# PEER routing order and the weighting of one-hots in a two-layer diffusion trunk on one core

## Chip, cores and metric

The kernel runs on one core of one Trainium2 chip, in fp32. The metric is the device time of one execution in microseconds. The median of three runs of the kernel before is 4514.6 us (4512.26 to 4514.82).

## The reference, cut to what matters

Two layers, each an attention or scan mixer followed by a PEER channel mixer, over 512 latent and 256 context tokens of width 1024. The change touches PEER alone. In PEER every token scores 2 x 128 sub-keys in each of 8 heads, takes the 16 best of each half, the 16 best of their 256 sums, and so picks 8 x 16 = 128 of 16384 experts. Each expert is a row `u` and a row `v`.

```python
def _peer(x, w_q, sub_keys, u, v):
    def one(xb):
        qh = (xb @ w_q).reshape(PEER_TOKENS, PEER_HEADS, 2, PEER_HALF)
        s = jnp.einsum('thpd,hpnd->thpn', qh, sub_keys).astype(jnp.float32)
        s1, i1 = lax.top_k(s[:, :, 0], PEER_TOPK)
        s2, i2 = lax.top_k(s[:, :, 1], PEER_TOPK)
        cand = (s1[..., :, None] + s2[..., None, :]).reshape(PEER_TOKENS, PEER_HEADS, PEER_TOPK * PEER_TOPK)
        sc, ci = lax.top_k(cand, PEER_TOPK)
        e = jnp.take_along_axis(i1, ci // PEER_TOPK, axis=-1) * PEER_N_KEYS + \
            jnp.take_along_axis(i2, ci % PEER_TOPK, axis=-1)
        gate = jax.nn.softmax(sc, axis=-1)
        ue, ve = u[e], v[e]
        act = jax.nn.gelu(jnp.einsum('thkd,td->thk', ue, xb).astype(jnp.float32), approximate=False)
        return jnp.einsum('thk,thkd->td', (gate * act).astype(ve.dtype), ve)
```

Layer 0 mixes 768 tokens (6 tiles of 128), layer 1 only the 512 latent ones (4 tiles).

## The kernel before

The kernel is written by hand: for each engine a list of instructions in a fixed order, joined by semaphores. `PeerPlan` (from L1394) splits the tiles of a layer in two kinds.

**Gathered tiles** (`GT`: 3 in layer 0, 2 in layer 1) fetch the rows of their picks. Pool issues one indirect DMA for each of the 128 picks of a tile (`issue`, L1626), every one with 128 rows of `u` and `v`, 8 KB each, into a ring of 6 slots, later 8. VectorE forms the dot product with the token (`dot`, L2008), ACT makes the gelu and multiplies it by the gate (`weigh`, L1706 and L1708), VectorE adds the weighted row (`add_pick`, L1980).

**Dense tiles** (`DT`: 3 and 2) go through all experts instead. In 128 blocks of 128 experts, TensorE multiplies a `uT` block with the tokens (`score_block`, L2158), ACT takes the gelu (L1740), Pool multiplies by G (`weigh_block`, L1644), TensorE multiplies with the `v` block (`value_block`, L2167). G is the matrix of gates, zero where an expert isn't picked.

G is built ahead of the blocks (`build_G`, L2148), from one-hot matrices, four tokens a step, 32 steps a tile. VectorE compares a ramp with the two halves of the picked index, which gives `hotA` and `hotB` (`hot`, L1961 and L1964), Pool multiplies `hotA` by the gates (`weighted_hot`, L1634), TensorE multiplies the two, four matmuls a step, ACT moves the result into `pieces` (`move_G`, L1733), and SyncE stores every fourth step to DRAM (`gd`, L1582). Three buffers of one-hots (`HOTS`) and four PSUM banks lie between them. `load_G` (L1556) brings 1/16 of G back at a time. The part for blocks 0 to 7 lies over the sub-keys `skT` and the queries `qT`, the one for 8 to 15 over the query weights.

Ahead of that stands the routing. A pass (`score_pass`) forms the queries of a set of tiles (`queries`, L2106) with 16 chunks of the query weights, which SyncE loads through three buffers (L1563), and then their scores against the keys (`key_scores`, L2119); ACT moves both out of PSUM (L1689, L1696). A unit is what fills one PSUM bank: four chunks for one tile, two for two tiles, one for three. VectorE searches the scores (`search`), then routes a tile in 13 steps: candidates and their best 16 (0 to 5), softmax input and decoding (6 to 12), with an exponential on ACT between them (`gate_exp`, L1700).

The order in layer 0: output projection, residual and norm of the tiles (`mixed_out`, L2079; `add_mixed`, `normalise`, whose last instruction at L1822 raises `fn`), the transpose `turn_f` (L2090). Pass 0 is the first gathered tile alone, after three tiles are normed; its routing runs between the norms of the others, and its first six gathers go out at once. Pass 1 holds the three dense tiles, pass 2 the two remaining gathered ones. VectorE routes two dense tiles, the hots of tile 0 follow, then the third dense routing, then the hots of tiles 1 and 2. The searches of pass 2 and the routings of the other gathered tiles lie inside the block loop. Layer 1 is alike with two dense tiles in pass 1 and one gathered tile in pass 2.

`upto(j)` ties the picks to the blocks: by block j, (j + 1)/122 of them are summed. In the loop Pool's queue holds, in turn, `weigh_block(j)` and the gathers for which a slot will be free.

Of the kernel before, what the change touches and what calls it, by code (L numbers as in the profile page):

```python
# [21 lines left out]
P = 128  # L22
D = 1024
DC = D // P
# [22 lines left out]
PICKS = PH * TOPK  # L47
# [1346 lines left out]
class PeerPlan:  # L1394


    def __init__(self, layer):
# [4 lines left out]
        self.SEQ = [self.GT[0]] + self.DT + self.GT[:0:-1]  # L1402
        self.passes = [[0], list(range(1, 1 + self.nd)), list(range(1 + self.nd, self.nt))]
        self.units = [(p, m, 4 // len(self.passes[p])) for p in range(3)
                      for m in range(0, 2 * PH, 4 // len(self.passes[p]))]
        self.first = [[u[0] for u in self.units].index(p) for p in range(3)] + [len(self.units)]
# [13 lines left out]
    def pos(self, g):  # L1420
        return 0 if g == 0 else self.nt - g
# [6 lines left out]
def peer(core, layer):  # L1428
# [13 lines left out]
    SEARCH2 = first[3] - first[2]  # L1442
    CAND2 = [0, 2 * SEARCH2, 44]
    EXP_BLOCK = [0, CAND2[1] + 7, CAND2[2] + 7]

    upto = plan.upto

    with ExitStack() as ctx:
# [13 lines left out]
        scm = work[:, 9216:10240].rearrange("p (a x) -> p a x", a=2)  # L1462
        pieces = work[:, 10368:14464].rearrange("p (a j t) -> p a j t", a=2, t=16)
        wqb = work[:, 10368:13440].rearrange("p (a c n) -> p a c n", a=3, c=DC)
        fTo = work[:, 14464:16512].rearrange("p (c t) -> p c t", c=DC)
        GC = 8 * nd * P
        G = (work[:, 0:GC], work[:, 10368:10368 + GC])
        hb = work[:, 13440:14464]
        W = work[:, 14464:14464 + 3 * nd * P].rearrange("p (a n) -> p a n", a=3)
        acc = (sb("acc", [P, D]), work[:, 15616:16640])  # L1470
        hold = h[:].rearrange("p i d -> p (i d)")
# [12 lines left out]
        pk = sb("pk", [P, 3, PICKS])  # L1484
# [36 lines left out]

        def unit_scores(n):

            if units[n][0] < 2:
                x = scm[:, n % 2, :]
            else:
                x = sc2[:, n - first[2], :]
            return x[:, 0:units[n][2] * unit_tiles(n) * KEYS]

        @block.sync  # L1530
        def _(sp):
# [78 lines left out]
        def _(pool):  # L1610
# [39 lines left out]
            pool.wait_ge(S["mixed"], nt)  # L1650
            issue(0)
            for d in range(nd):
                for q in range(32):
                    weighted_hot(d, q)
            pool.wait_ge(S["G"], 32 * nd)
# [6 lines left out]
        def _(act):  # L1662
# [8 lines left out]
            def move_f(pos):  # L1671
                act.wait_ge(S["tr"], pos + 1)
                if 1 <= pos <= nd:
                    dst = fTD[:, :, (pos - 1) * P:pos * P]
                else:
                    at = 0 if pos == 0 else (pos - 1 - nd) * P
                    dst = fTo[:, :, at:at + P]
# [13 lines left out]
            def move_s(n):  # L1691
                act.wait_ge(S["s"], n + 1)
                if 2 <= n < first[2]:
# [31 lines left out]

            def move_G(d, q):
# [14 lines left out]

            root(0)
# [4 lines left out]
            for n in range(first[1] + 1):  # L1747
# [639 lines left out]
```

## Time and profile before

| | us |
|---|---|
| median of 3 runs | 4514.6 |
| the profiled execution, as timed | 4517.24 |
| its span in the profile | 4515.4 |
| TensorE busy | 3861.9 (86%) |
| VectorE busy | 3208.8 (71%) |
| Pool busy | 1843.0 (41%) |
| ACT busy | 956.0 (21%) |

The page splits the span in 40 slices of about 113 us and prints a digit for each, the busy share in tenths. Layer 0's PEER block loop takes slices 13 to 24, layer 1's slices 31 to 39. A busy TensorE need not be at its peak, since ends of matmuls are modelled, and each fp32 matmul leaves two records. Times "from ... to" below are microseconds from the span's start.

### The profile page before, as it was taken

The numbers are of one execution on the slowest core, as the hardware profiler recorded it, in microseconds if no ns is written. First come the engines' busy times: TensorE is split into PE (matmuls) and PEld (weight loads), VectorE is DVE, ScalarE is ACT, GpSimd is POOL, SyncE is SP. The second block draws the span as 40 slices with busy tenths as digits, with TensorE's granted clock in tenths as the row PEclk, the third lists the DMA queues.
The fourth block names the chain that finished last, engine by engine and source line by source line (L and its number), as shares of the span: only waits on it lengthen the run. The fifth ranks groups of instructions, "written<-read, shape, count | busy, mean of one in ns | idle before, by whom it ended". The sixth has DMA issues, their size and how long they took to land. (4 is left out here: it accounts for less than half of the span.)

```text
span 4515.4 us, 44793 instructions
## 1 busy us (share of the span) xinstructions
PE 3861.9 (86%) x15617; PEld 2556.1 (57%) x15617; DVE 3208.8 (71%) x5492; ACT 956.0 (21%) x2696; POOL 1843.0 (41%) x1285
## 2 busy tenths in 40 slices
PE   6985689898579999899999996888957889889887
PEld 4875667556454445454444443676856556556554
DVE  5868678376998997797777772053899976667663
ACT  2324422111221111121111112231122111111111
POOL 4226357000464555465555541210045444444441
PEclk7997899999789999999999998989988999999998
DMA  3110056533239999999999991202535999999995
GB/s 127 61 43 1 1 175 207 180 146 127 84 131 366 407 419 414 413 410 419 415 418 417 413 405 56 91 1 95 200 128 226 417 417 419 416 415 417 420 417 208
DMA packets 343679, 1189.70 MB, mean 263 GB/s; under 512 B 24160, under 2 KB 163616, under 8 KB 256416
## 3 DMA queue, kind: packets, MB, share of 16 engines
q0 software_dynamic: 92160, 671.13, 35.6%
q1 hardware_dynamic: 247552, 502.08, 30.0%
q10 hardware_dynamic: 3744, 13.63, 0.8%
q8 instruction: 126, 2.06, 0.2%
q14 instruction: 97, 0.79, 0.0%
HBM read 1135.27 MB, written 51.48 MB: 263 GB/s over the span
## 5 line engine op out<-in xcount | busy, mean ns | idle before, releaser
L2167 PE MATMUL peer_bank<-h,peer_work 128*128 128x512 f32 x2560 | 1199.9, 617 | 187.1 <-POOL peer_work L1644 187.0
L1626 POOL DMA_INDIRECT ring<-in_uv,peer_idx x508 | 729.1, 1435 | 840.8 <-DVE peer_idx L1942 440.9
L2167 PEld LDWEIGHTS peer_bank<-h,peer_work 128*128 128x128 f32 x2560 | 505.1, 199 | 763.9 <-issue 537.3
L2008 DVE CUSTOM_DVE_ANT_0 ring<-ring,peer_fb 128x1024 f32<-128x1024 f32 x508 | 660.2, 1300 | 30.5 <-DMA ring<-in_uv,peer_idx 29.1
L1644 POOL TENSOR_TENSOR peer_work<-ring,peer_work 128x384 f32<-128x384 f32 (+1 forms) x256 | 254.4, 994 | 794.5 <-ACT ring L1740 432.3
L2158 PE MATMUL peer_bank<-peer_fTD,peer_work 128*128 128x384 f32 (+1 forms) x2048 | 572.1, 432 | 0.0
L2158 PE MATMUL peer_bank<-peer_fTD,h 128*128 128x384 f32 (+1 forms) x2048 | 571.8, 433 | 0.0
L1980 DVE SCALAR_TENSOR_TENSOR peer_acc<-ring,peer_wts,peer_acc 128x1024 f32<-128x1024 f32 x313 | 424.6, 1357 | 204.8 <-ACT peer_wts L1708 204.6
L2158 PEld LDWEIGHTS peer_bank<-peer_fTD,peer_work 128*128 128x128 f32 x2048 | 389.1, 190 | 203.8 <-issue 61.9
L2158 PEld LDWEIGHTS peer_bank<-peer_fTD,h 128*128 128x128 f32 x2048 | 389.0, 190 | 201.5 <-issue 59.3
L1740 ACT ACTIVATE ring<-peer_bank 128x384 f32<-128x384 f32 (+1 forms) x256 | 111.7, 437 | 1426.5 <-PE peer_bank L2158 1424.2
L1980 DVE SCALAR_TENSOR_TENSOR peer_work<-ring,peer_wts,peer_work 128x1024 f32<-128x1024 f32 x191 | 261.9, 1371 | 206.0 <-ACT peer_wts L1708 205.9
L1634 POOL TENSOR_TENSOR peer_work<-peer_work,peer_pT 128x512 f32<-128x512 f32 x160 | 227.2, 1420 | 364.0 <-DVE peer_work L1961 364.0
L2148 PE MATMUL peer_bank<-peer_work 128*128 128x128 f32 x1280 | 233.1, 339 | 96.9 <-POOL peer_work L1634 95.3
L2148 PEld LDWEIGHTS peer_bank<-peer_work 128*128 128x128 f32 x1280 | 199.3, 238 | 131.3 <-POOL peer_work L1634 131.3
L1706 ACT ACTIVATE peer_acts<-peer_dots 128x1 f32<-128x1 f32 x640 | 125.4, 196 | 580.6 <-DVE peer_dots L2008 579.1
L1961 DVE TENSOR_TENSOR peer_work<-peer_iota,peer_pT 128x512 f32<-128x512 f32 x160 | 241.0, 1506 | 0.0
L1626 POOL DMA_INDIRECT peer_work<-in_uv,peer_idx x132 | 196.4, 1488 | 82.6 <-DVE peer_acc L1980 32.0
L1708 ACT ACTIVATE peer_wts<-peer_acts,peer_gate 128x1 f32<-128x1 f32 x640 | 188.4, 294 | 20.8
L137 POOL TENSOR_TENSOR proj_wL<-proj_wf,proj_wH 128x1024 fp32r<-128x1024 f32 x38 | 95.7, 2521 | 200.6 <-DVE proj_wH L133 200.6
L137 POOL TENSOR_TENSOR att_adalow<-att_ada,att_adahigh 128x1280 fp32r<-128x1280 f32 x40 | 147.3, 3681 | 73.2 <-DVE att_adahigh L133 73.2
L2008 DVE CUSTOM_DVE_ANT_0 peer_work<-peer_work,peer_fb 128x1024 f32<-128x1024 f32 x132 | 169.0, 1280 | 7.2 <-DMA peer_work<-in_uv,peer_idx 6.9
(277 smaller groups left out, 5077.5 us busy)
## 6 DMA issues: line engine op xcount, KB each, us to landing
h<-in_vb SPq DMA_DIRECT2D x256, 512.0 KB, 9.0
h<-in_uT SPq DMA_DIRECT2D x128, 512.0 KB, 9.6
peer_work<-in_uT SPq DMA_DIRECT2D x128, 512.0 KB, 8.0
peer_work<-in_wqm SPq DMA_DIRECT2D x96, 512.0 KB, 4.2
att_ada<-in_ada_w SPq DMA_DIRECT2D x40, 1024.0 KB, 5.0
gd<-peer_work SPq DMA_DIRECT2D x40, 1024.0 KB, 3.8
peer_work<-gd SPq DMA_DIRECT2D x16, 1536.0 KB, 32.7
peer_work<-gd SPq DMA_DIRECT2D x16, 1024.0 KB, 27.0
```

The source lines that it names most:

```text
L137: return engine.tensor_tensor(low.bitcast(F32R), x, high, ALU.subtract)
L1626: nc.gpsimd.indirect_dma_start(ring[plan.slot[p]], None, core.dram[f"uv{layer}"], bass.IndirectOffsetOnAxis(ap=idx[:, g % 2, k:k + 1], axi ...
L1634: nc.gpsimd.tensor_tensor(hotA[:, n % HOTS], hotA[:, n % HOTS], pT[:, d % 2, 2, 4 * q:4 * q + 4].unsqueeze(2).to_broadcast([P, 4, P]), ALU ...
L1644: nc.gpsimd.tensor_tensor(W[:, j % 3, :].rearrange("p (e t) -> p e t", t=16), gelus[:, j % 4, :].rearrange("p (e t) -> p e t", t=16), g, A ...
L1706: nc.scalar.activation(acts[:, g % 2, k:k + 1], dots[:, g % 2, k:k + 1], ACT.Gelu).then_inc(S["act"], 1)
L1708: nc.scalar.activation(wts[:, g % 2, k:k + 1], acts[:, g % 2, k:k + 1], ACT.Copy, scale=gate[:, g % 2, k:k + 1]).then_inc(S["w"], 1)
L1961: nc.vector.tensor_tensor(hotA[:, n % HOTS], iota128.unsqueeze(1).to_broadcast([P, 4, P]), pT[:, d % 2, 0, 4 * q:4 * q + 4].unsqueeze(2).t ...
L1980: nc.vector.scalar_tensor_tensor(out=a, in0=v, scalar=wts[:, g % 2, k:k + 1], in1=a, op0=ALU.mult, op1=ALU.add).then_inc(S["acc"], 1)
L2008: nc.vector.tensor_tensor_reduce(u, u, fb[g % 2][:], 1.0, 0.0, ALU.mult, ALU.add, dots[:, g % 2, k:k + 1]).then_inc(S["dot"], 1)
L2148: last = nc.tensor.matmul(bank[:, n % 4, :].rearrange("p (j t) -> p t j", t=4)[:, t, :], hotA[:, n % HOTS, t, :], hotB[:, n % HOTS, t, :], ...
L2158: last = nc.tensor.matmul(bank_s(j)[:, 0:nd * P], u[:, c, :], fTD[:, c, :], start=(c == 0), stop=(c == DC - 1))
L2167: last = nc.tensor.matmul(bank[:, 2 * d + half, :], W[:, j % 3, d * P:(d + 1) * P], v_slot[j % 4][:, half * 512:half * 512 + 512], start=( ...
```

## The change

Four edits, all in PEER:

- The order of the tiles (`SEQ`) becomes dense tiles first, then the first gathered tile, then the others. Every dense tile and the first gathered one gets a pass of its own over the 16 chunks; the others share the last pass. `CHUNKS` is 80 in layer 0 and 64 in layer 1, where 48 were loaded.
- All dense tiles are routed before the first hot. The search and routing of the first gathered tile come after the last hot, and with them the first gathers. Its scores wait in `sc0`, in the ring.
- In layer 0 two of the eight units of the last pass stay before `build_G`; the other six, and in layer 1 all four, come after it. `load_G(0)` now waits for all scores.
- `weighted_hot` moves from Pool to ACT, as four activations per step, each with a scale per partition. ACT runs one weighting ahead of `move_G`.

Buffers move to make room (`pieces` and `sc0` in `core.ring`, `pk` doubled, `fTg` in `acc[0]`). The diff, cut:

```diff
-        self.SEQ = [self.GT[0]] + self.DT + self.GT[:0:-1]
-        self.passes = [[0], list(range(1, 1 + self.nd)), list(range(1 + self.nd, self.nt))]
+        self.SEQ = self.DT + [self.GT[0]] + self.GT[:0:-1]
+        self.passes = [[p] for p in range(self.nd + 1)] + [list(range(self.nd + 1, self.nt))]
+        self.ahead = 2 if layer == 0 else 0
...
+    REST = first[nd + 1]
+    CHUNKS = 16 * (nd + 2)
+    CHUNKS_AHEAD = min(CHUNKS, plan.chunks_done(REST + plan.ahead - 1) + 3)
...
@@ sync
-            for x in range(48):
+            for x in range(CHUNKS_AHEAD):
+                load_wq(x)
...
+            for x in range(CHUNKS_AHEAD, CHUNKS):
+                load_wq(x)
             for i in range(2):
                 sp.wait_ge(s_piece[i], 16 * (NE // 2))
+            sp.wait_ge(S["s"], NU)
+            load_G(0)
             sp.wait_ge(S["G"], 32 * nd)
-            load_G(0)
             load_u(2)
             load_u(3)
+            sp.wait_ge(S["q"], CHUNKS)
             load_G(1)
...
@@ gpsimd
-            def weighted_hot(d, q):
-                n = 32 * d + q
-                pool.wait_ge(S["eqA"], n + 1)
-                nc.gpsimd.tensor_tensor(hotA[:, n % HOTS], hotA[:, n % HOTS],
-                                        pT[:, d % 2, 2, 4 * q:4 * q + 4].unsqueeze(2).to_broadcast([P, 4, P]),
-                                        ALU.mult).then_inc(S["hotA"], 1)
...
+            pool.wait_ge(S["G"], 32 * nd)
+            for i in range(2):
+                pool.wait_ge(s_piece[i], 16 * (NE // 2))
             issue(0)
...
@@ scalar
+            def weighted_hot(n):
+                d, q = divmod(n, 32)
+                act.wait_ge(S["eqA"], n + 1)
+                for t in range(4):
+                    at = 4 * q + t
+                    last = nc.scalar.activation(hotA[:, n % HOTS, t, :], hotA[:, n % HOTS, t, :], ACT.Copy,
+                                                scale=pT[:, d % 2, 2, at:at + 1])
+                last.then_inc(S["hotA"], 1)
...
+            move_units(REST, REST + plan.ahead)
+            weighted_hot(0)
             for d in range(nd):
                 for q in range(32):
+                    if d == 1 and q == 31 and nd == 3:
+                        move_picks(2)
+                    if 32 * d + q + 1 < 32 * nd:
+                        weighted_hot(32 * d + q + 1)
                     move_G(d, q)
+            move_units(REST + plan.ahead, NU)
+            gate_exp(nd, gate[:, 0])
...
@@ vector
+            for d in range(1, nd):
+                search_pass(d)
+                for step in range(13):
+                    route_dense(d, step)
             for d in range(nd):
                 for q in range(32):
                     hot(d, q)
+            search_pass(nd)
+            for step in range(13):
+                route_gathered(0, 0, nd, step)
...
@@ tensor
+            turn_f(nt - 1)
+            score_units(first[1], first[2])
+            turn_picks(0, first[2])
+            for p in range(2, nd + 1):
+                score_units(first[p], first[p + 1])
+            turn_picks(1, first[nd + 1])
+            if plan.ahead:
+                score_units(REST, REST + plan.ahead)
...
+            pe.wait_ge(S["pT"], nd)
+            score_units(REST + plan.ahead, NU)
             pe.wait_ge(S["sc"], NU)
             score_block(0)
```

## Rows read from the trace of the kernel before

**Rows 1.** Stretches: us; busy us of PE, PEld, DVE, ACT, POOL; clock, DMA, GB/s.

```profile
1380.00:1520.00 140.00, 140.00 (x382) 72.39 (x381) 131.10 (x309) 25.30 (x93) 77.47 (x53) 1.00 0.99 398
1520.00:2700.00 1180.00, 1118.03 (x2973) 570.92 (x2972) 925.08 (x1244) 206.94 (x787) 638.16 (x443) 0.98 1.02 415
...
3560.00:4440.00 880.00, 766.29 (x2559) 495.67 (x2558) 587.22 (x727) 135.39 (x563) 382.52 (x332) 0.93 1.02 417
```

**Rows 2.** Order of time, end of layer 0's loop: start, us, engine, line.

```profile
2773.76 1.23 DVE L1995 TENSOR_TENSOR h<-peer_acc,peer_work 128x1024 f32<-128x1024 f32 x1 [54.23 <-PE peer_bank L2167]
```

**Rows 3.** Order of time, before layer 0's first value block.

```profile
1361.81 1.21 DVE L2008 CUSTOM_DVE_ANT_0 ring<-ring,peer_fb 128x1024 f32<-128x1024 f32 x1
...
1363.41 0.37 SPq L1556 DMA_DIRECT2D peer_work<-gd  x1
...
1374.43 2.05 PE L2167 MATMUL peer_bank<-h,peer_work 128*128 128x512 f32 x2 [5.20 <-POOL peer_work L1644]
```

**Rows 4.** Order of time, before layer 1's loop, SyncE's queue.

```profile
3456.35 0.37 SPq L1556 DMA_DIRECT2D peer_work<-gd  x1
```

**Rows 5.** Stretches, columns as in rows 1: a mixer stage; building G.

```profile
520.00:560.00 40.00, 27.11 (x206) 23.94 (x204) 15.94 (x25) 14.84 (x24) 0.81 (x1) 0.95 0.00 1
1230.00:1355.00 125.00, 87.53 (x491) 74.69 (x490) 125.00 (x123) 36.44 (x61) 86.75 (x62) 0.84 0.30 126
```

**Rows 6.** Order of time, first steps of building G in layer 0.

```profile
1134.00 0.68 DVE L1961 TENSOR_TENSOR peer_work<-peer_iota,peer_pT 128x512 f32<-128x512 f32 x1
...
1134.77 1.41 POOL L1634 TENSOR_TENSOR peer_work<-peer_work,peer_pT 128x512 f32<-128x512 f32 x1 [145.66 <-DVE peer_work L1961]
...
1135.21 1.53 DVE L1961 TENSOR_TENSOR peer_work<-peer_iota,peer_pT 128x512 f32<-128x512 f32 x1
...
1142.38 1.16 PE L2148 MATMUL peer_bank<-peer_work 128*128 128x128 f32 x8 [0.89 <-POOL peer_work L1634]
...
1148.53 3.21 PE L2148 MATMUL peer_bank<-peer_work 128*128 128x128 f32 x16 [0.21 <-POOL peer_work L1634]
```

**Rows 7.** ACT's groups by shape: count, busy us, mean ns, idle before.

```profile
L1708 ACT ACTIVATE peer_wts<-peer_acts,peer_gate 128x1 f32<-128x1 f32 x640 | 188.4, 294 | 20.8
L1706 ACT ACTIVATE peer_acts<-peer_dots 128x1 f32<-128x1 f32 x640 | 125.4, 196 | 580.6 <-DVE peer_dots L2008 579.1 <-issue 1.1
...
L452 ACT ACTIVATE proj_aT<-proj_pt,modc 128x128 f32<-128x128 f32 x48 | 17.3, 474 | 1.7 <-PE proj_pt L634 1.7
...
L1700 ACT ACTIVATE peer_pk<-peer_pk 128x128 f32<-128x128 f32 x5 | 1.5, 309 | 10.5 <-DVE peer_pk L1894 10.3
```

**Rows 8.** Order of time, VectorE: the last fn of each layer.

```profile
964.72 1.22 DVE L1822 TENSOR_TENSOR peer_fb<-peer_fb,peer_work 128x1024 f32<-128x1024 f32 x1
...
3202.43 1.22 DVE L1822 TENSOR_TENSOR peer_fb<-peer_fb,peer_work 128x1024 f32<-128x1024 f32 x1
```

**Rows 9.** Order of time, TensorE: queries of one one-tile unit.

```profile
879.85 9.04 PE L2106 MATMUL peer_bank<-peer_work 128*128 128x128 f32 x64 [3.27 <-DMA peer_work<-in_wqm]
```

**Rows 10.** Order of time, VectorE: search of four lists, repeated.

```profile
3221.60 0.87 DVE L1834 MAX8 peer_top<-peer_work 128x8 f32<-128x128 f32 x4
...
3226.67 0.87 DVE L1834 MAX8 peer_top<-peer_work 128x8 f32<-128x128 f32 x4
```

**Rows 11.** Order of time, Pool: around the third dense routing.

```profile
1227.32 1.42 POOL L1634 TENSOR_TENSOR peer_work<-peer_work,peer_pT 128x512 f32<-128x512 f32 x1 [27.67 <-DVE peer_work L1961]
```

**Rows 12.** Order of time, TensorE: queries of two-tile units.

```profile
1097.78 7.07 PE L2106 MATMUL peer_bank<-peer_work 128*128 128x256 f32 x32
...
1105.58 7.07 PE L2106 MATMUL peer_bank<-peer_work 128*128 128x256 f32 x32
```

**Rows 13.** Order of time, Pool: first gather; first product, layer 1.

```profile
981.79 1.11 POOL L1626 DMA_INDIRECT ring<-in_uv,peer_idx  x1 [180.79 <-DVE peer_idx L1942]
...
3318.79 1.42 POOL L1634 TENSOR_TENSOR peer_work<-peer_work,peer_pT 128x512 f32<-128x512 f32 x1 [92.22 <-DVE peer_work L1961]
```

**Rows 14.** The page's part 3, the gathers' queue: packets, MB, share.

```profile
q0 software_dynamic: 92160, 671.13, 35.6%
```

More of the change, by code:

```diff
@@ L1401, in __init__ @@
         self.ng, self.nd = len(self.GT), len(self.DT)
-        self.SEQ = [self.GT[0]] + self.DT + self.GT[:0:-1]
-        self.passes = [[0], list(range(1, 1 + self.nd)), list(range(1 + self.nd, self.nt))]
-        self.units = [(p, m, 4 // len(self.passes[p])) for p in range(3)
+        self.SEQ = self.DT + [self.GT[0]] + self.GT[:0:-1]
+        self.passes = [[p] for p in range(self.nd + 1)] + [list(range(self.nd + 1, self.nt))]
+        self.units = [(p, m, 4 // len(self.passes[p])) for p in range(self.nd + 2)
                       for m in range(0, 2 * PH, 4 // len(self.passes[p]))]
-        self.first = [[u[0] for u in self.units].index(p) for p in range(3)] + [len(self.units)]
+        self.first = [[u[0] for u in self.units].index(p) for p in range(self.nd + 2)] + [len(self.units)]
+        self.ahead = 2 if layer == 0 else 0
         self.homes = [t for t in self.DT + self.GT] + ([4, 5] if layer == 1 else [])
@@ L1418, in upto, with buffer, turned @@
         return min(self.total, self.early + -(-(self.total - self.early) * (j + 1) // 122))
-    def pos(self, g):
-        return 0 if g == 0 else self.nt - g
+    def buffer(self, pos):
+        return pos % 2 if pos < self.nd else (0 if pos == self.nd else 1)
+    def turned(self, pos):
+        return max((p + 1 for p in range(pos) if self.buffer(p) == self.buffer(pos)), default=0)
     def chunks_done(self, n):
@@ L1520, in unit_tiles, with turned_f @@
             return len(plan.passes[units[n][0]])
+        def turned_f(p):
+            return fTD[:, :, p * P:(p + 1) * P] if p < nd else (fTg if p == nd else fTo[:, :, 0:len(plan.passes[p]) * P])
         def unit_scores(n):
-            if units[n][0] < 2:
+            p = units[n][0]
+            if p < nd:
                 x = scm[:, n % 2, :]
+            elif p == nd:
+                x = sc0[:, n - first[nd], :]
             else:
-                x = sc2[:, n - first[2], :]
+                x = sc2[:, n - REST, :]
             return x[:, 0:units[n][2] * unit_tiles(n) * KEYS]
@@ L1692, in move_s @@
                 act.wait_ge(S["s"], n + 1)
-                if 2 <= n < first[2]:
+                if 2 <= n < first[nd]:
                     act.wait_ge(S["found"], n - 1)
@@ L1740, in gelu_block, with move_units @@
                 nc.scalar.activation(gelus[:, j % 4, :], bank_s(j)[:, 0:nd * P], ACT.Gelu).then_inc(S["gelu"], 1)
+            def move_units(lo, hi):
+                for n in range(lo, hi + 1):
+                    if n < hi:
+                        move_q(n)
+                    if n > lo:
+                        move_s(n - 1)
+                    if n == first[2] + 2:
+                        gate_exp(1, pk[:, 1, 2])
             root(0)
@@ L1746, in _ @@
             root(2)
-            for n in range(first[1] + 1):
-                if n < first[1]:
-                    move_q(n)
-                if n > 0:
-                    move_s(n - 1)
+            move_units(first[0], first[1])
             for pos in range(2, nt - 1):
@@ L2022, in _, with search_pass @@
                 normalise(pos)
[L2023 to L2025 removed]
+            def search_pass(p):
+                for n in range(first[p], first[p + 1]):
+                    search(n)
+                found_wait(first[p + 1] - 1)
+            search_pass(0)
             routed = 0
             for pos in range(3, nt):
[L2028 to L2030 removed]
+                for step in range(routed, 7 if pos == nt - 1 else 3 * (pos - 2)):
+                    route_dense(0, step)
+                    routed = step + 1
                 add_mixed(pos)
                 normalise(pos)
[L2033 to L2039 removed]
+            for step in range(routed, 13):
+                route_dense(0, step)
+            for d in range(1, nd):
+                search_pass(d)
+                for step in range(13):
+                    route_dense(d, step)
             for d in range(nd):
@@ L2042, in _ @@
                     hot(d, q)
-                if d == 0 and nd == 3:
-                    route_dense(2)
+            search_pass(nd)
+            for step in range(13):
+                route_gathered(0, 0, nd, step)
             for j in range(NB):
                 if j % 2 == 0 and j // 2 < SEARCH2:
-                    search(first[2] + j // 2)
+                    search(REST + j // 2)
                 for g in range(1, ng):
@@ L2177, in _ @@
             pe.wait_ge(S["skT"], 16)
-            score_pass(0)
+            score_units(first[0], first[1])
             for pos in range(3, nt):
```

140 lines of the change are left out of this document (57 added, 83 removed).

## The prediction, made before the changed kernel ran

> **What bounds the kernel now.** The chain of waits stays inside the final norm and says nothing of the rest, so I went by the 40 slices of the page, then by the busy time of stretches, then by the order of instructions at the seams. The slices show two long stretches, one per layer, with full DMA engines. These are the block loops of PEER: 128 blocks of `u` and `v` for the dense tiles, and with them the gathered picks. From 1520 to 2700 us the DMA share is 1.02 at 415 GB/s, from 3560 to 4440 us 1.02 at 417 GB/s, and VectorE is busy 78% and 67% of the time [rows 1]. The first 140 us of layer 0's loop differ: TensorE has no gap and VectorE works 131 of 140 us, with DMA at 0.99. The last six blocks have no picks, and TensorE alone runs them out: VectorE waits 54.23 us for it [rows 2]. So a loop lasts as long as its bytes, and it ends sooner only if it starts sooner or moves less.
>
> What starts it is the load of G, at 1363.41 in layer 0, with the first value block at 1374.43 [rows 3], and at 3456.35 in layer 1 [rows 4]. Ahead of it one step of building G repeats 96 and 64 times. VectorE sets its pace: 123 operations in 125.00 busy us of 125, two to a step, 2.04 us [rows 5]. The one-hot A takes 1.53 us of that. The very first A, before Pool had anything to do, took 0.68; Pool's multiplication beside it takes 1.41 [rows 6].
>
> **The change part by part.** (a) Gates on ACT. Pool's 160 products go. With Pool silent A should cost 0.68 us as the first one did, B costs the rest of a step today, some 0.6 to 0.7, so VectorE needs about 1.36 us and stops being the bound. ACT gets four copies of 128x128 with a pointer scale beside the move of G. No such copy is in the trace, so I build it: a 128x128 activation in SBUF lasts 309 ns; a pointer scale costs 294 minus 196 = 98 ns more; the 48 activations of line 452 last 474 ns but fill only 17.3 us, 360 ns each, so 0.11 us of each overlaps the next [rows 7]. That is 0.30 us each, 1.19 us for four; with the move of G (128x512, estimated at 0.6 from the same rows by its width, less 0.11) 1.68 us per step. The queue on ACT is weighting n+1, then moving n. Behind the move's wait for TensorE stands the next weighting, and behind that TensorE. Its four matmuls take 1.16 us at full clock and fit under 1.68, but two steps took 3.21 us when the clock was low [rows 6], and the granted clock of the stage is 0.84 [rows 5]. A third of the steps at some 2.05 instead of 1.68 gives 1.80; a clock of 1.0 gives 1.68. Another stretch in which TensorE was busy 27 of 40 us had 0.95 [rows 5]. I take 1.80; the ends are 1.60 (copies overlap more) and 2.23 (four in-place copies that do not overlap, 4 x 0.407 + 0.60).
>
> The Trainium skill, "ScalarE: Activation LUTs", section Rules for kernel authors, gives a multiply to VectorE and not to ScalarE, which speaks against this move. On VectorE a third operation of 0.68 us would make the step 2.04 us, as long as today's, and the whole gain of (a) would be gone; for a stage that VectorE paces the rows speak for ACT, slower as its product is.
>
> (b) Layer 0's order. The head is as before up to the last `fn`, made by 965.9 [rows 8]. Then `turn_f` of the last tile stands ahead of pass 1, so TensorE waits for that `fn`, where it went straight into the three-tile pass at 956: 10 us given away. A one-tile unit takes 9.04 us with its small stalls on weights [rows 9]; four and a tail make 37 us. Three such passes from 967 on, with 1.3 us for turning picks, reach 1079.3. The 32 more weight loads (16 MB) fall where DMA has room, its share there being 0.30 or less [rows 5]. VectorE beside it: the rest of dense 0's routing, 15 us, to 981; search at 5.07 us per four lists, 20.3 per tile [rows 10]; a routing some 27 us, since Pool sat idle 27.67 us over one [rows 11]. Pass 1's search ends at 1010, its routing at 1037, pass 2's search (held till then by the two score buffers) at 1057, the third routing at 1084. TensorE is held by none of it, as pass 3 has score buffers of its own. ACT then does an exponential and the picks (3 us), TensorE two units of the last pass (7.8 us each [rows 12]) to 1098.3, and ACT starts weighting at 1099. Before, Pool started at 1134.77 [rows 6] and stopped 27.67 us for the third routing. The last move of G comes at 1099 + 96 x 1.80 + 3 = 1275.
>
> (c) What moved behind it. TensorE still owes six units, 6 x 7.8 + 1 = 47.8 us, to 1322.8. SP's load of G now waits for all scores too, because it overwrites the keys: 1323 against 1363.41, 40.4 us sooner. VectorE meanwhile searches the first gathered tile (20.3) and routes it (27), but its softmax needs the exponential that ACT has queued behind those units: index at 1326, first gather at 1326.5. Pool has only the block weights behind that, which need G anyway; with an empty ring its `issue` waits for sums that VectorE has not made. (d) The price: six gathers had landed long before (first issue at 981.79 [rows 13]); now they are inside the loop. A pick is 671.13 MB / 640 = 1.049 MB [rows 14]; six are 6.29 MB, at 416 GB/s 15.1 us per layer, all of it in a loop bound by bytes. VectorE also had 12.6 us of head start over the first value block (1361.81 to 1374.43) [rows 3]; now its first pick lands with that block. I charge 2 us per layer, at worst 12.6. Layer 0: -40.4 + 15.1 + 2 = -23.3.
>
> (e) Layer 1. The last `fn` is made by 3203.6 [rows 8]; pass 1 runs 3204.5 to 3241.5, pass 2 3242.8 to 3279.8, with the second routing, to 3274.5, under it. Weighting starts at 3281.2 against Pool's 3318.79 [rows 13]. The last move of G ends at 3281.2 + 64 x 1.80 + 2 = 3398.4. Then comes a whole pass of 37 us: load of G at 3435.2 against 3456.35, -21.2. Search and routing end at 3442, the first gather follows; G and four `u` blocks (4.2 MB, 10 us) fill the DMA till then. -21.2 + 15.1 + 2 = -4.1.
>
> **Sum.** -27.4 us on the profiled execution's own 4517.2 gives 4489.8; that execution lies 2.6 us above the median, so 4487. A step of 0.01 us more costs 1.6 us.
>
> **Rivals.** R1, slower: the step ends on TensorE at its low clock, or on copies that do not overlap, at 2.15 us. 160 x 0.35 = 56 us: 4543. It decides from 1.80 + 27.4/160 = 1.97 us on. For it: the pair of steps of 3.21 us and the clock of 0.84; against it: the step of 1.16 us beside them. The Trainium skill, "TensorE: Matmul & The Clock Gate", section "A second HAM failure mode: psum-queue depth-cycling", has it that short idle gaps between groups of matmuls keep the clock going back and forth; the stage's 0.84 agrees, and the new step keeps a gap. R2, faster: the six picks cost nothing, because TensorE and not bytes paced the loop's first 140 us [rows 1]. -30 us: 4457. Against it: the full DMA afterwards has to carry them. R3, no change: the ring starts empty, VectorE paces the first blocks, and the 12.6 us of head start is lost in each layer: +21 us, 4508. R4: A's 1.53 us has another cause than Pool, the step is 2.2 and the time 4551; the 0.68 us of the first A [rows 6] speaks against it.
>
> **How the numbers follow.** Forecast 0.52 (its own range 4466 to 4504, from 1.68 to 1.90 us per step), R2 0.15, R3 0.14, R1 0.14, R4 0.05. A measurement of this kernel can tell 0.2%, 9 us, from no change. Faster: the forecast, R2 and a little of R3, 0.70; same: the rest of R3, 0.13; slower: R1 and R4, with the far end of R3, 0.17. The range goes 7 us beyond R2 and stops inside R1: 4450 to 4526.
>
> **What would show it.** Right: A at 0.68 us, copies starting every 0.30 us, a step of 1.68 to 1.90; first weighting near 1099 and 3281, loads of G near 1323 and 3435, DMA full from then on. Wrong: a step near 2.1 with ACT waiting for TensorE (R1); a loop no longer than before from the load of G to the last value block (R2), or over 25 us longer (R3); A still at 1.5 (R4).

## The result and the profile after

| | before | after |
|---|---|---|
| device time, median of 4 runs (us) | 4513.43 (4511.91 to 4514.82) | 4446.72 (4441.33 to 4453.44) |
| ratio, 95% interval | | 0.9851 (0.9839 to 0.9864) |
| the profiled execution, as timed | 4517.24 | 4453.44 |
| its span | 4515.4 | 4451.4 |

The kernel became 66.7 us faster. I had put 27.4 us on the change and 4487 us on the result; 4446.7 lies below the end of my range. The profiled execution of the changed kernel is 6.7 us above its median. The two traces differ by 64.0 us, and the points below are read from them.

The page after, parts 1 and 2 in part:

```profile
PE 3835.7 (86%) x16385; PEld 2566.4 (58%) x16385; DVE 3085.2 (69%) x5492; ACT 1123.1 (25%) x3328; POOL 1616.2 (36%) x1125
...
PEclk7997889999999999999999997989999999999998
DMA  3110046547359999999999991203548999999995
```

Pool lost 227 us of work, 160 products of 1.42 us, and ACT gained 167 us for the same multiplications. In slices 11 and 12, where G is built, the clock now has a 9 (7 and 8 before); in slice 10 DMA is at 7 tenths (3 before), with the weights of the added passes.

Building G, by stretches of layer 0 and layer 1 (columns as in [rows 1]; [rows 5] has the stage before):

```profile
1140.00:1200.00 60.00, 42.18 (x294) 35.14 (x292) 47.04 (x73) 60.00 (x183) 0.00 (x0) 1.00 0.39 162
3240.00:3335.00 95.00, 66.56 (x461) 55.64 (x461) 74.67 (x116) 95.00 (x290) 0.00 (x0) 1.00 0.41 170
```

The third and fourth busy columns, VectorE and ACT, have changed places. ACT is now the engine without a gap (60.00 of 60, 95.00 of 95), VectorE works 78% of the time, and the granted clock is 1.00 where it was 0.84. That figure is a mean over the stretch: 1.00 is TensorE's upper level, 2.4 GHz, throughout, and values below 1.00 mean that part of the stretch ran at the lower level, 1.2 GHz. One step in order of time:

```profile
1199.54 0.69 DVE L1991 TENSOR_TENSOR peer_work<-peer_iota,peer_pT 128x512 f32<-128x512 f32 x1 [0.35 <-PE peer_bank L2179]
1199.63 0.79 ACT L1756 ACTIVATE ring<-peer_bank 128x512 f32<-128x512 f32 x1
...
1200.10 1.48 ACT L1745 ACTIVATE peer_work<-peer_work,peer_pT 128x128 f32<-128x128 f32 x4
...
1201.27 0.79 ACT L1756 ACTIVATE ring<-peer_bank 128x512 f32<-128x512 f32 x1
...
1201.64 1.16 PE L2179 MATMUL peer_bank<-peer_work 128*128 128x128 f32 x8 [0.49 <-ACT peer_work L1745]
...
1203.29 1.16 PE L2179 MATMUL peer_bank<-peer_work 128*128 128x128 f32 x8 [0.49 <-ACT peer_work L1745]
```

A is back at 0.69 us with Pool silent, as the first A was [rows 6]. On ACT the move of G begins at 1199.63, the four copies 0.47 us later, the next move 1.17 us after that: 0.29 us a copy, and a step of 1.64 to 1.65 us. TensorE waits 0.49 us of it for ACT.

The seams: SyncE's first load of G, Pool's first gather, TensorE's first value block, and VectorE's wait at the end of the loop, first layer 0, then layer 1.

```profile
1306.02 0.38 SPq L1572 DMA_DIRECT2D peer_work<-gd  x1
1308.86 1.10 POOL L1649 DMA_INDIRECT ring<-in_uv,peer_idx  x1 [503.41 <-DVE peer_idx L1968]
...
1320.31 1.95 PE L2198 MATMUL peer_bank<-h,peer_work 128*128 128x512 f32 x4 [3.10 <-POOL peer_work L1660]
...
2727.07 1.23 DVE L2025 TENSOR_TENSOR h<-peer_acc,peer_work 128x1024 f32<-128x1024 f32 x1 [54.23 <-PE peer_bank L2198]
...
3377.09 0.38 SPq L1572 DMA_DIRECT2D peer_work<-gd  x1
...
4425.78 1.22 DVE L2025 TENSOR_TENSOR h<-peer_work 128x1024 f32<-128x1024 f32 x1 [36.40 <-PE peer_bank L2198]
```

Layer 0's load of G comes at 1306.02 instead of 1363.41 [rows 3], and its loop ends 46.7 us sooner (2727.07 against 2773.76 [rows 2]), so it gave back 10.7 us between the two. Layer 1 ends 64.3 us sooner than in the trace before:

```profile
4490.05 1.23 DVE L1995 TENSOR_TENSOR h<-peer_work 128x1024 f32<-128x1024 f32 x1 [36.40 <-PE peer_bank L2167]
```

Its own part is 17.6 us: 32.6 at the load of G, less 15.0 in its loop. Inside the loops the stretches look much as before (columns as above; compare [rows 1]):

```profile
1320.00:1480.00 160.00, 150.95 (x402) 77.50 (x403) 147.65 (x344) 27.83 (x102) 85.80 (x59) 0.97 1.01 408
1480.00:2600.00 1120.00, 1063.41 (x2827) 542.38 (x2826) 872.40 (x1171) 196.23 (x745) 611.19 (x422) 0.98 1.02 415
3520.00:4380.00 860.00, 755.78 (x2503) 486.98 (x2504) 562.43 (x676) 128.17 (x544) 373.70 (x325) 0.94 1.02 415
```

### The profile page after: what moved, and what is told of

Read it like the earlier page. It is cut to its first block and busy times, and to the rows that moved or that the text cites. A ratio compares the mean times of both kernels' runs of the same rounds, so it can differ in the third digit from the quotient of the medians.

```text
span 4451.4 us, 46833 instructions
## 1 busy us (share of the span) xinstructions
PE 3835.7 (86%) x16385; PEld 2566.4 (58%) x16385; DVE 3085.2 (69%) x5492; ACT 1123.1 (25%) x3328; POOL 1616.2 (36%) x1125
## 3 DMA queue, kind: packets, MB, share of 16 engines
q1 hardware_dynamic: 254464, 527.25, 32.6%
## 5 line engine op out<-in xcount | busy, mean ns | idle before, releaser
L2179 PE MATMUL peer_bank<-peer_work 128*128 128x128 f32 x1280 | 187.6, 291 | 80.7 <-ACT peer_work L1745 80.4
L2179 PEld LDWEIGHTS peer_bank<-peer_work 128*128 128x128 f32 x1280 | 157.6, 194 | 110.8 <-ACT peer_work L1745 106.2
L1745 ACT ACTIVATE peer_work<-peer_work,peer_pT 128x128 f32<-128x128 f32 x640 | 218.1, 488 | 0.8 <-DVE peer_work L1991 0.8
L2138 PE MATMUL peer_bank<-peer_fTD,peer_work 128*128 128x128 f32 x1280 | 155.6, 280 | 14.6 <-DMA peer_work<-in_wqm 13.6
```

The costliest lines, as they stand in the source:

```text
L1745: last = nc.scalar.activation(hotA[:, n % HOTS, t, :], hotA[:, n % HOTS, t, :], ACT.Copy, scale=pT[:, d % 2, 2, at:at + 1])
L2138: last = nc.tensor.matmul(bank_q(n)[:, m * ntl * P:(m + 1) * ntl * P], wqb[:, x % 3, c, :], turned_f(p)[:, c, :], start=(c == 0), stop=(c ...
L2179: last = nc.tensor.matmul(bank[:, n % 4, :].rearrange("p (j t) -> p t j", t=4)[:, t, :], hotA[:, n % HOTS, t, :], hotB[:, n % HOTS, t, :], ...
```

## The experiments

Eleven kernels, each timed beside the kernel before. My theory after the comparison: ACT's queue paces the step at 1.65 us and not at 1.80, since TensorE's clock did not fall; that is 24 of the 36.6 us that are missing, and the rest lies in the price of the six picks and in small starts. Differences in microseconds are differences of the ratios times 4513.

| | median | ratio, interval |
|---|---|---|
| pool_gates | 4500.97 | 0.9967 (0.9957 to 0.9976) |
| before_act_gates | 4451.17 | 0.9855 (0.9839 to 0.9872) |
| before_late_gathers | 4540.43 | 1.0051 (1.0035 to 1.0068) |
| six_fewer | 4410.63 | 0.9774 (0.9757 to 0.9791) |
| fifth_copy | 4494.68 | 0.9952 (0.9937 to 0.9968) |
| vector_gates | 4465.81 | 0.9894 (0.9877 to 0.9910) |
| none_ahead | 4456.41 | 0.9874 (0.9858 to 0.9891) |
| fused_hot | 4433.13 | 0.9826 (0.9809 to 0.9843) |
| before_fused | 4442.41 | 0.9841 (0.9825 to 0.9858) |
| split_one | 4407.10 | 0.9762 (0.9745 to 0.9778) |
| split_two | 4409.62 | 0.9763 (0.9747 to 0.9780) |

### The order alone, the gates alone

**pool_gates**, the changed kernel with Pool's product back (the diff is cut, here and below):

```diff
-                for t in range(4):
-                    at = 4 * q + t
-                    last = nc.scalar.activation(hotA[:, n % HOTS, t, :], hotA[:, n % HOTS, t, :], ACT.Copy,
-                                                scale=pT[:, d % 2, 2, at:at + 1])
-                last.then_inc(S["hotA"], 1)
...
+                nc.gpsimd.tensor_tensor(hotA[:, n % HOTS], hotA[:, n % HOTS],
+                                        pT[:, d % 2, 2, 4 * q:4 * q + 4].unsqueeze(2).to_broadcast([P, 4, P]),
+                                        ALU.mult).then_inc(S["hotA"], 1)
```

> The changed kernel with its new order, but the gates multiplied by Pool again, as before. My theory after the first comparison: ScalarE's queue paces the new step at 1.65 us, and putting the gates back on Pool brings A back to 1.5 us and the step to 2.04 us, with a granted clock near 0.84. That is 160 x 0.39 = 62 us more than the 4446.7 of the changed kernel: 4509, so that the order alone is worth only some 4 us against the kernel before. By the terms of my prediction the order alone costs 11 us (-27.4 + 160 x 0.24): 4524. Rival: the order brought most of the gain, and the step matters little: 4470 or below.

**before_act_gates**, the kernel before with the same edit the other way round: Pool's products go, ACT's queue gets one weighting ahead of each `move_G`.

> The kernel before with its old order, and only the gates moved to ScalarE as four copies a step, one step ahead of the move of G. My theory: the step falls from 2.04 to 1.65 us and TensorE's granted clock holds 1.00, 160 x 0.39 = 62 us sooner: 4451. By the step of 1.80 that I predicted, a third of the steps at a low clock, -38 us: 4475. Rival: the clock held in the changed kernel only because its new order keeps TensorE busy up to the first step; here it stays at 0.84 and the step above 1.7, 4465 to 4475.

Measured: the order alone 14.9 us faster than the kernel before, the gates alone 65 us, both together 67 us. Nearly the whole gain is the gates. The stage in both runs, first pool_gates:

```profile
1140.00:1200.00 60.00, 40.33 (x239) 34.09 (x238) 60.00 (x59) 17.92 (x30) 41.56 (x30) 0.88 0.33 136
```

then before_act_gates:

```profile
1230.00:1320.00 90.00, 63.35 (x439) 52.85 (x438) 70.81 (x112) 90.00 (x276) 0.00 (x0) 1.00 0.38 161
```

With Pool back, VectorE is full again (A 1.50 us) and the clock is down; with the gates on ACT, in the old order too, ACT is full and the clock 1.00. So the rival that the clock held only thanks to the new order falls. My expectation of 4509 for pool_gates was 8 us too high. I had not counted that without ACT's copies the first weighting need not wait for ACT's queue (its first product stands among the rows below; see also none_ahead).

Why then is the new order worth 15 us in one pair and 2 us in the other? before_act_gates at its seams, load of G and end of the loop for each layer:

```profile
1327.61 0.37 SPq L1556 DMA_DIRECT2D peer_work<-gd  x1
...
2736.47 1.23 DVE L1999 TENSOR_TENSOR h<-peer_acc,peer_work 128x1024 f32<-128x1024 f32 x1 [54.23 <-PE peer_bank L2171]
...
3394.12 0.37 SPq L1556 DMA_DIRECT2D peer_work<-gd  x1
...
4426.60 1.23 DVE L1999 TENSOR_TENSOR h<-peer_work 128x1024 f32<-128x1024 f32 x1 [36.41 <-PE peer_bank L2171]
```

Against it the changed kernel loads G 21.6 us sooner in layer 0 and, counted from the end of layer 0's loop, 7.6 us sooner in layer 1 (650.0 against 657.6 us): 29.2 us. Its loops are longer by 12.2 us (1421.0 against 1408.9) and 16.2 us (1048.7 against 1032.5): 28.4 us. The order buys an earlier start and pays for it with six picks a layer inside the loop. pool_gates, its first product and the same four rows:

```profile
1086.72 1.33 POOL L1657 TENSOR_TENSOR peer_work<-peer_work,peer_pT 128x512 f32<-128x512 f32 x1 [283.17 <-DVE peer_work L1989]
...
1332.21 0.38 SPq L1572 DMA_DIRECT2D peer_work<-gd  x1
...
2751.89 1.23 DVE L2023 TENSOR_TENSOR h<-peer_acc,peer_work 128x1024 f32<-128x1024 f32 x1 [54.23 <-PE peer_bank L2196]
...
3426.74 0.38 SPq L1572 DMA_DIRECT2D peer_work<-gd  x1
...
4473.01 1.23 DVE L2023 TENSOR_TENSOR h<-peer_work 128x1024 f32<-128x1024 f32 x1 [36.41 <-PE peer_bank L2196]
```

The last `fn` of layer 0 varies by some 9 us between the traces (957.7 to 966.3), though the instructions up to it are the same, so I count layer 0's start from it. Against before_act_gates (`fn` at 966.32) the changed kernel then gains 20.2 us there and not 21.6, 27.8 in all, for loops 28.4 longer. Against the kernel before, pool_gates (`fn` at 961.11) gains 27.6 and 7.7 us, 35.3 in all, for loops 9.3 and 12.6 longer, 21.9 in all. So beside Pool's gates the start gains 7.5 us more: the first product comes 125.6 us after `fn`, the changed kernel's first weighting 132.9 us after it (rows under none_ahead). The loops lose 6.5 us less; no run shows why.

### What six picks cost

**before_late_gathers**, the kernel before with one line moved:

```diff
-            issue(0)
             for d in range(nd):
                 for q in range(32):
                     weighted_hot(d, q)
             pool.wait_ge(S["G"], 32 * nd)
+            issue(0)
```

> The kernel before with one edit: Pool issues the first six gathers of each layer behind its products, when G is built, and not ahead of them. It prices the six picks inside the loop by themselves. My prediction: 15.1 us of bytes and 2 us of head start in each layer, +34 us: 4547. By the stretches of the changed kernel, 10.7 us in layer 0 and 15.0 us in layer 1, +26 us: 4539. Rival (R2): six picks cost nothing in layer 0, +15 us: 4528, or nothing in either: 4513.

**six_fewer**, the changed kernel; the last six picks of each layer are left out:

```diff
-        self.total = self.ng * PICKS
+        self.total = self.ng * PICKS - 6
```

> The changed kernel with the last six picks of each layer left out (those six of the last gathered tile's 128 are not added). It prices six picks in the loop of the changed kernel. If bytes bound both loops, 15.1 us in each layer, 30 us: 4417. If they cost in this kernel what the late gathers cost in the kernel before, 16.1 in layer 0 and 10.8 in layer 1 by its trace, 27 us: 4420. Rival: six picks cost nothing and the loops were longer for another reason: 4447.

Late gathers cost 23 us (16 to 31) in the kernel before; six fewer picks give 35 us in the changed one. R2, that they cost nothing, falls in both. before_late_gathers at the seam and the ends of its loops:

```profile
1365.55 0.37 SPq L1556 DMA_DIRECT2D peer_work<-gd  x1
...
1388.19 1.19 PE L2167 MATMUL peer_bank<-h,peer_work 128*128 128x512 f32 x1 [17.86 <-POOL peer_work L1644]
...
2789.84 1.23 DVE L1995 TENSOR_TENSOR h<-peer_acc,peer_work 128x1024 f32<-128x1024 f32 x1 [54.23 <-PE peer_bank L2167]
...
3469.68 0.37 SPq L1556 DMA_DIRECT2D peer_work<-gd  x1
...
4516.92 1.23 DVE L1995 TENSOR_TENSOR h<-peer_work 128x1024 f32<-128x1024 f32 x1 [36.40 <-PE peer_bank L2167]
```

From the load of G to the end it takes 1424.3 and 1047.2 us, against 1410.4 and 1033.7 before: 13.9 and 13.5 us more. Most of layer 0's is paid at once: the first value block starts 22.6 us after the load of G, where it took 11.0 [rows 3]. Five gathers are issued in the five microseconds before that load. In the changed kernel the first gather comes behind the load, and the block starts 14.3 us after it, so there the price is spread over the loop. six_fewer, the same four rows:

```profile
1299.27 0.38 SPq L1572 DMA_DIRECT2D peer_work<-gd  x1
...
2700.98 1.22 DVE L2025 TENSOR_TENSOR h<-peer_acc,peer_work 128x1024 f32<-128x1024 f32 x1 [54.23 <-PE peer_bank L2198]
...
3348.83 0.38 SPq L1572 DMA_DIRECT2D peer_work<-gd  x1
...
4380.93 1.23 DVE L2025 TENSOR_TENSOR h<-peer_work 128x1024 f32<-128x1024 f32 x1 [36.41 <-PE peer_bank L2198]
```

1401.7 and 1032.1 us, 19.3 and 16.6 less than the changed kernel. In all these comparisons six picks cost between 9.3 and 19.3 us a layer; the 15.1 us by bytes lies in the middle.

### What paces the step, and what the clock does

**fifth_copy**, the changed kernel with one more copy on ACT, in 146 steps:

```diff
                 act.wait_ge(S["eqA"], n + 1)
+                if 4 <= n < 32 * nd - 3:
+                    at = n // 2 % 2 * P
+                    nc.scalar.activation(bank[:, 6 + n % 2, at:at + P], pT[:, d % 2, 0, :], ACT.Copy,
+                                         scale=pT[:, d % 2, 2, 4 * q:4 * q + 1])
                 for t in range(4):
```

> The changed kernel with a fifth 128x128 copy with a pointer scale on ScalarE in 146 of the 160 steps; its product goes to a part of PSUM that nobody reads. If ScalarE's queue paces the step, each costs 0.29 us: 1.94 us a step, 146 x 0.29 = 42 us, 4489. Rival: TensorE or VectorE paces it, ScalarE has slack and the time stays near 4447. It also looks at the clock: if TensorE's clock follows the gaps between its groups of matmuls, 1.16 of 1.94 us busy shows a granted clock below 1.00, between the 1.00 of the changed kernel and the 0.84 of the kernel before, and the time would still be 4489, as 1.38 us of matmuls fit under 1.94. If it shows 1.00 here, the low clock of the kernel before had another cause than the gap.

**vector_gates**, the changed kernel with the product as a third operation on VectorE; ACT's copies go:

```diff
+                dve.wait_ge(S["eqA"], n + 1)
+                nc.vector.tensor_tensor(hotA[:, n % HOTS], hotA[:, n % HOTS],
+                                        pT[:, d % 2, 2, 4 * q:4 * q + 4].unsqueeze(2).to_broadcast([P, 4, P]),
+                                        ALU.mult).then_inc(S["hotA"], 1)
```

> The changed kernel with the gates multiplied by VectorE itself, as a third broadcast operation of 128x512 a step, with ScalarE out of it. The prediction said 3 x 0.68 = 2.04 us a step and none of the step's gain left: 160 x 0.39 = 62 us above the changed kernel, 4509, as the run with Pool's gates. Rival: the multiplication reads its own product and must wait for it, some 0.1 to 0.2 us more a step: up to 4540.

fifth_copy is 46 us slower than the changed kernel (42 expected): ACT has no slack. Its stage, late in layer 0:

```profile
1200.00:1280.00 80.00, 56.30 (x316) 48.06 (x315) 50.11 (x79) 77.97 (x238) 0.00 (x0) 0.83 0.30 125
```

The clock is 0.83 again, with Pool silent and in the new order. vector_gates, in the same stage:

```profile
1140.00:1200.00 60.00, 38.90 (x271) 32.36 (x269) 60.00 (x101) 19.72 (x34) 0.00 (x0) 1.00 0.35 145
```

Here VectorE is full and the clock 1.00. The step of each follows from the view of one line's instructions, here the 64 moves of G in layer 1: shortest, median and longest in ns, then the first and the last start in us. The changed kernel:

```profile
L1756 ACT ACTIVATE ring<-peer_bank x64: 575/691/809, 3235.4 to 3339.0; 128x512 f32<-128x512 f32 x64
```

fifth_copy:

```profile
L1760 ACT ACTIVATE ring<-peer_bank x64: 573/587/599, 3256.9 to 3379.7; 128x512 f32<-128x512 f32 x64
```

vector_gates:

```profile
L1747 ACT ACTIVATE ring<-peer_bank x64: 597/597/597, 3240.4 to 3354.0; 128x512 f32<-128x512 f32 x64
```

Over 63 intervals that is 1.64, 1.95 and 1.80 us. vector_gates was to give 2.04 and 4509; it gave 4465.8, 19 us above the changed kernel. The second compare and the product on VectorE:

```profile
1181.19 0.68 DVE L1982 TENSOR_TENSOR peer_work<-peer_iota,peer_pT 128x512 f32<-128x512 f32 x1
1181.79 0.68 DVE L1986 TENSOR_TENSOR peer_work<-peer_work,peer_pT 128x512 f32<-128x512 f32 x1
```

Each lasts 0.68 us, but they start 0.60 apart, and so does the first compare, 0.60 ahead of these. I had overlapped ACT's copies in the sum and not VectorE's operations.

### Two units fewer ahead

**none_ahead**, the changed kernel:

```diff
-        self.ahead = 2 if layer == 0 else 0
+        self.ahead = 0
```

> The changed kernel with no unit of the last pass ahead of building G in layer 0 (two there now). The prediction priced an owed unit at 7.8 us on the path to the load of G, and put the first weighting at 1099, held by the two units in ScalarE's queue; VectorE's first one-hots stand ready at 1090 in the trace. So the load of G comes 2 x 7.8 us later for the units and some 7 us sooner for the start: +8 us, 4455. Rival: the start does not move, +16 us: 4463. Other rival: something else holds the load of G, and the two units cost nothing behind it: 4440.

10 us slower, as expected within the interval. Last `fn` and first weighting, none_ahead:

```profile
959.99 1.23 DVE L1846 TENSOR_TENSOR peer_fb<-peer_fb,peer_work 128x1024 f32<-128x1024 f32 x1
...
1086.26 0.99 ACT L1745 ACTIVATE peer_work<-peer_work,peer_pT 128x128 f32<-128x128 f32 x3 [9.18 <-DVE peer_work L1991]
...
1310.06 0.38 SPq L1572 DMA_DIRECT2D peer_work<-gd  x1
```

and the changed kernel:

```profile
964.92 1.23 DVE L1846 TENSOR_TENSOR peer_fb<-peer_fb,peer_work 128x1024 f32<-128x1024 f32 x1
...
1097.83 0.39 ACT L1745 ACTIVATE peer_work<-peer_work,peer_pT 128x128 f32<-128x128 f32 x1
```

From `fn` on the weighting starts 6.6 us sooner (126.3 against 132.9) and the load of G comes 9.0 us later (350.1 against 341.1): 15.6 us for two units, 7.8 each, as priced. The two units in ACT's queue cost the start what they save at the end, all but 9 us.

### A shorter step

**fused_hot**, the changed kernel with A and its gates made in one operation a column, ACT's copies gone; **before_fused** is the same in the old order:

```diff
-                nc.vector.tensor_tensor(hotA[:, n % HOTS], iota128.unsqueeze(1).to_broadcast([P, 4, P]),
-                                        pT[:, d % 2, 0, 4 * q:4 * q + 4].unsqueeze(2).to_broadcast([P, 4, P]),
-                                        ALU.is_equal).then_inc(S["eqA"], 1)
+                for t in range(4):
+                    at = 4 * q + t
+                    last = nc.vector.tensor_scalar(hotA[:, n % HOTS, t, :], iota128, pT[:, d % 2, 0, at:at + 1],
+                                                   pT[:, d % 2, 2, at:at + 1], ALU.is_equal, ALU.mult)
+                last.then_inc(S["hotA"], 1)
```

> The changed kernel, but VectorE makes A with its gates in one go: four operations of 128x128 with two pointer scalars (equal, then times the gate) in place of the broadcast compare and of ScalarE's four copies. ScalarE keeps only the move of G. The nearest row is the 128x128 operation with two constants in the decoding of picks, 295 ns each alone and 173 ns each in a row. At 173 ns A takes 0.69 us, VectorE some 1.38 us a step, and VectorE paces it: 160 x 0.27 = 43 us less than the changed kernel, 4403. Rival: pointer scalars do not overlap, 4 x 0.30 = 1.18 us for A, a step of 1.86 us, +34 us: 4480. The granted clock should be 1.00, as TensorE's pauses are shorter still.

> The same one-operation A in the old order of the kernel before. It tells whether the new order is worth anything once the step is short. By the first four runs the new order is worth 15 us with the gates on Pool, but only 2 us with the gates on ScalarE, where ScalarE's queue holds the first weighting back behind two units. With the gates on VectorE nothing holds it back, so the new order should be worth 10 to 15 us again: this kernel 10 to 15 us above the run with the new order. Rival: the order is worth nothing whenever the step is short, and both give the same time within 4 us.

fused_hot is 11 us faster than the changed kernel, where 43 were expected. The columns start 0.26 us apart and not 0.17 (x4 in the second row), and VectorE paces a step of 1.63 us (102.5 us over the 63 intervals between layer 1's moves of G):

```profile
1180.53 0.70 DVE L1984 TENSOR_TENSOR peer_work<-peer_iota,peer_pT 128x512 f32<-128x512 f32 x1
1181.14 1.12 DVE L1981 TENSOR_SCALAR peer_work<-peer_iota,peer_pT 128x128 f32<-128x128 f32 x4
1182.16 0.69 DVE L1984 TENSOR_TENSOR peer_work<-peer_iota,peer_pT 128x512 f32<-128x512 f32 x1
```

Between the two orders lie 7 us by the ratios and 9 by the medians. The intervals of the ratios overlap, but all four times with the new order (4430.96 to 4439.05) lie below all four with the old one (4441.19 to 4445.39). With a short step the order is worth some 7 to 9 us, less than the 10 to 15 that I expected and more than the rival's 4.

**split_one** shares the work: one column in one operation on VectorE, three compared there and weighted on ACT. **split_two** has two and two.

```diff
-                nc.vector.tensor_tensor(hotA[:, n % HOTS], iota128.unsqueeze(1).to_broadcast([P, 4, P]),
-                                        pT[:, d % 2, 0, 4 * q:4 * q + 4].unsqueeze(2).to_broadcast([P, 4, P]),
+                nc.vector.tensor_tensor(hotA[:, n % HOTS, 1:4], iota128.unsqueeze(1).to_broadcast([P, 3, P]),
+                                        pT[:, d % 2, 0, 4 * q + 1:4 * q + 4].unsqueeze(2).to_broadcast([P, 3, P]),
                                         ALU.is_equal).then_inc(S["eqA"], 1)
+                for t in range(1):
+                    at = 4 * q + t
+                    nc.vector.tensor_scalar(hotA[:, n % HOTS, t, :], iota128, pT[:, d % 2, 0, at:at + 1],
+                                            pT[:, d % 2, 2, at:at + 1], ALU.is_equal, ALU.mult)
...
-                for t in range(4):
+                for t in range(1, 4):
                     at = 4 * q + t
                     last = nc.scalar.activation(hotA[:, n % HOTS, t, :], hotA[:, n % HOTS, t, :], ACT.Copy,
```

> The changed kernel with the weighting shared: of the four columns of a step VectorE makes one with its gate in one operation (0.26 us, from the run with all four made so) and compares the other three in one operation of 128x384, ScalarE weights these three. Each copy taken from ScalarE should shorten its 1.65 us by 0.29 us, to 1.36; VectorE needs 0.26 + 0.46 + 0.60 = 1.32 us, TensorE 1.16. 160 x 0.29 = 46 us less: 4400, better than all so far. Rival: the step has a floor of some 1.6 us from the chain VectorE, ScalarE, TensorE with three buffers, as the run with all gates on VectorE had 1.63 too; then 4433 to 4447.

> The same with two columns made by VectorE in one operation each and two weighted by ScalarE. ScalarE needs 1.65 - 0.58 = 1.07 us, VectorE 0.51 + 0.31 + 0.60 = 1.42 us and paces the step: 160 x 0.23 = 37 us less than the changed kernel, 4410. If ScalarE alone were what counts, this would beat the other split: 4355 to 4370, with TensorE's 1.16 us as the floor. Rival, the floor of 1.6 us: 4433 to 4447.

Both beat both kernels: 40 us below the changed one, 107 below the kernel before. There is no floor at 1.6. One step of split_one:

```profile
1179.77 0.58 ACT L1756 ACTIVATE ring<-peer_bank 128x512 f32<-128x512 f32 x1
...
1180.25 0.97 ACT L1745 ACTIVATE peer_work<-peer_work,peer_pT 128x128 f32<-128x128 f32 x3
...
1181.12 0.58 ACT L1756 ACTIVATE ring<-peer_bank 128x512 f32<-128x512 f32 x1
...
1181.27 1.16 PE L2183 MATMUL peer_bank<-peer_work 128*128 128x128 f32 x8 [0.20 <-ACT peer_work L1745]
```

1.35 us from move to move, TensorE waiting 0.20 of it: the copy that left ACT took its 0.29 us along. VectorE needs about as long: its three operations start 0.48, 0.26 and 0.60 us apart, 1.34 us. Over the whole of either build the mean is 1.40 to 1.41 us, and 160 x 0.25 is the 40 us that were measured, where 46 were expected.

## Why the prediction was wrong, step by step

**(a) The step: the term that failed.** That A falls to 0.69 us, that VectorE stops being the bound, that ACT's queue takes its place and that a copy costs 0.29 to 0.30 us all held. My sum for the queue was 1.68 us, the trace has 1.65. The failure is the 0.12 us on top: "A third of the steps at some 2.05 instead of 1.68 gives 1.80", taken from the clock of 0.84 in the old stage. The low clock did not carry over to the new step. Over layer 1's build every kernel with steps of 1.41 to 1.80 us had a clock of 0.98 to 1.00; with 1.95 us in fifth_copy it was 0.87 there and 0.83 late in layer 0, with some 2.04 us 0.84 to 0.88 in the stretches above and in [rows 5]. The Trainium skill, "TensorE: Matmul & The Clock Gate", section "A second HAM failure mode: psum-queue depth-cycling", which I let count for R1, ties the falling clock to short pauses between groups of matmuls. Here a pause of 0.49 us in each step left it at 1.00, and so did 0.65 us in vector_gates, while at 1.95 us it was down. And where it was down, fifth_copy paid 46 us for 146 copies, 0.31 each, hardly more than the copies. 160 x 0.15 = 24 us of the 36.6 us by which the two traces miss my sum: 19 us for the clock that did not fall, 5 us for a queue of 1.65 instead of 1.68. The rest is 8.5 us of picks priced too high (d) and some 4 us in the starts of the two loops.

**(b) Layer 0's order.** The first weighting came at 1097.83 (1099 forecast), held by the two units as I had put it. With 1.65 us a step the last move of G ended at 1259.7 and not at 1275.

**(c) Six owed units.** 46.3 us from the end of the last move to the load of G, 47.8 forecast; 7.8 us a unit again in none_ahead. The load of G at 1306.0 instead of 1323: 14.4 of the 17 us are the step.

**(d) The six picks.** 17.1 us a layer forecast (15.1 bytes, 2 for the start), 10.7 and 15.0 found. That picks in the loop cost time is shown by before_late_gathers and six_fewer; the size was 8.5 us too high over both layers, most of it in layer 0. That leans towards R2, for a part that the two runs do not settle, since their own prices spread from 13.5 to 19.3 us.

**(e) Layer 1.** Counted from the end of layer 0's loop its load of G came 32.6 us sooner than before, 21.2 forecast (the 3281 and 3435 of the forecast are times of the kernel before, without layer 0's gain; the first weighting came at 3232.74, 505.7 us after layer 0's loop, where 507.4 were forecast); 64 x 0.15 = 9.6 us of the difference is the step. Its loop paid 15.0 us. From the end of the last move of G to the load of G a whole pass took 37.5 us (36.8 forecast).

**The split between the edits** was the worst of it. My terms gave the gates 38 us and charged the order 11. The runs give the gates 65 us alone and the order 15 us alone or 2 us on top. The order fared better than forecast by 13 to 26 us: the picks were cheaper (28.4 or 21.9 us for both layers, 34.2 forecast), and with Pool's gates the start was not held at 1099.

**The rivals.** R1 (TensorE or ACT at 2.15 us) did not happen; R4 neither; R3's loss of 12.6 us a layer did not appear, as neither loop of the changed kernel grew over the kernel before by more than the 15.1 us of its picks' bytes. R2 gave the nearest time, 4457, but not for its reason: the loops did grow, by 25.7 us, and the step brought the result near that time. That R2 came nearest is luck.

**The multiply on VectorE.** I set the rule of the Trainium skill, "ScalarE: Activation LUTs", section Rules for kernel authors, against ACT and priced VectorE's way at 2.04 us and no gain. It has 1.80 us and keeps 48 of the 67 us. ACT is still better by 19 us, and the sharing of split_one, with part of the multiplication in VectorE's compare, is better than both by 40 us or more.

## What to carry to other kernels

When an engine that paced a stage is relieved, do not take the clock of TensorE for the new step from the row of the old one: the low clock came with the old step, and the step is what is being changed. Price each edit of a change by itself and on top of the other; here, with the gates on ACT, a start 28 us earlier and loops 28 us longer cancelled inside one edit, and the other edit carried the result. And where three engines share a repeated step, write down what each needs per step and move work in pieces until they are level: some 1.34, 1.35 and 1.16 us a step (VectorE, ACT, TensorE) beat every version in which one engine did all of it.

## What was not expected of the hardware

- Broadcast operations of VectorE on 128x512 fp32 last 0.68 us and start 0.60 us apart; next to Pool's products the same compare takes 1.50 us (pool_gates, mean of 160), and 0.69 us with Pool silent (mean of 160 in the changed kernel).
- A 128x128 operation with two pointer scalars starts every 0.26 us on VectorE and a 128x128 copy with a pointer scale every 0.29 us on ACT. Four of the first cost 1.03 us, where one compare of 128x512 costs 0.60.
- The granted clock beside the same four matmuls was 1.00 in steps of 1.80 us and 0.83 in steps of 1.95 us. The lower one cost the stage almost nothing: fifth_copy's step is 1.95 us, and five copies and a move on ACT's queue make 1.94.
